# Scores of a later block between the turns and the product: the TensorE order of a windowed attention

### Which function is being tuned?

```python
def windowed_gqa_attention(h, w_qkv, w_o, sink):      # 16 heads of 64, 4 key/value heads, WINDOW = 128
    ...
    def block(args):                                   # one block of 128 queries
        ...
        logits = jnp.einsum('bqkgd,bskd->bkgqs', qi, kb)
        logits = logits - slopes * dist
        logits = jnp.where(valid, logits, -jnp.inf)
        m = jnp.maximum(jnp.max(logits, axis=-1, keepdims=True), sink_l)
        p = jnp.exp(logits - m)
        denom = jnp.sum(p, axis=-1, keepdims=True) + jnp.exp(sink_l - m)
        probs = p / denom
        return jnp.einsum('bkgqs,bskd->bqkgd', probs, vb)
    out = lax.map(block, (qb, jnp.arange(nb)))         # 8 blocks
    return out @ w_o
```

### Which lines change?

The scores of block i+2 are no longer issued ahead of `product(i)`. They are issued inside it, behind the turns of its first two key tiles and ahead of the wait for the output copy and of the first multiplication with v.

```diff
                         turn(0)
                         turn(1)
+                        if i + 2 < NT:
+                            head_scores(i + 2)
                         if i >= 2:
                             pe.wait_ge(oT_ready, n - 1)
                         times_v(0)
...
                     head_scores(1)
                     value_rows(1)
                     for i in range(NT):
-                        if i + 2 < NT:
-                            head_scores(i + 2)
                         if i == 0:
                             pe.wait_ge(v_rows_ready, 2 * g + 2)
                         product(i)
```

### Where does the old version spend its time?

One profiled execution on the slowest core, in us unless ns is written; L12 is line 12 of the kernel. 1 busy time (PEld: TensorE's weight loads), 2 busy tenths in 40 slices (PEclk: granted clock), 3 DMA queues, 4 the chain that ended last, 5 costly groups with the idle time before them and its releaser, 6 DMA issues. The chain is left out here.

```text
span 2608.2 us, 34410 instructions
## 1 busy us (share of the span) xinstructions
PE 2319.6 (89%) x11464; PEld 1756.5 (67%) x11464; DVE 1870.2 (72%) x2461; ACT 1550.6 (59%) x2036; POOL 294.1 (11%) x258
## 2 busy tenths in 40 slices
PE   7899989579999999929999999998966999999991
PEld 6666658457777777627777777776854777777771
DVE  5675572579889889858556676556257889889885
ACT  5554460448777777725555565545044777777872
POOL 0000020012212101030000000003001222211112
PEclk9999999789999999959999999999987999999996
DMA  3013020479999999852000000002146999999985
GB/s 121 25 54 98 24 73 33 172 254 398 399 396 398 401 397 397 325 175 90 25 25 24 24 24 19 5 24 69 36 172 221 395 396 399 403 398 399 404 351 213
DMA packets 129501, 538.48 MB, mean 206 GB/s; under 512 B 23232, under 2 KB 52032, under 8 KB 80288
## 3 DMA queue, kind: packets, MB, share of 16 engines
q1 hardware_dynamic: 110496, 470.62, 47.2%
q0 software_dynamic: 18944, 67.12, 7.3%
HBM read 487.50 MB, written 50.20 MB: 206 GB/s over the span
## 5 line engine op out<-in xcount | busy, mean ns | idle before, releaser
L1519 DVE TENSOR_TENSOR m_lo_gate<-m_raw_gate,m_hi_gate 128x2048 fp32r<-128x2048 f32 x132 | 297.7, 2290 | 93.4 <-ACT m_hi_gate L1514 82.5
L1519 DVE TENSOR_TENSOR m_lo_up<-m_raw_up,m_hi_up 128x2048 fp32r<-128x2048 f32 x128 | 292.4, 2284 | 3.4 <-ACT m_hi_up L1514 3.2
L1514 ACT CAST m_hi_down<-m_raw_down 128x2048 fp32r<-128x2048 f32 x124 | 236.2, 1906 | 87.7 <-PEq L859 43.2
L1519 DVE TENSOR_TENSOR m_lo_down<-m_raw_down,m_hi_down 128x2048 fp32r<-128x2048 f32 x124 | 279.3, 2283 | 4.0 <-ACT m_hi_down L1514 3.8
L1514 ACT CAST m_hi_up<-m_raw_up 128x2048 fp32r<-128x2048 f32 x128 | 244.4, 1911 | 24.2 <-DMA m_raw_up<-in_moe_w_up_dram 24.1
L1514 ACT CAST m_hi_gate<-m_raw_gate 128x2048 fp32r<-128x2048 f32 x132 | 247.0, 1908 | 8.2 <-DMA m_raw_gate<-in_moe_w_gate_dram 8.1
L1633 PE MATMUL m_G<-m_hi_gate,m_x_hi 128*96 128x512 f32 x512 | 204.8, 400 | 16.0 <-DVE m_x_lo L1743 16.0
L1633 PE MATMUL m_U<-m_hi_up,m_x_hi 128*96 128x512 f32 x512 | 205.2, 401 | 0.0
L1634 PE MATMUL m_G<-m_hi_gate,m_x_lo 128*96 128x512 f32 x512 | 204.1, 399 | 0.0
L1635 PE MATMUL m_G<-m_lo_gate,m_x_hi 128*96 128x512 f32 x512 | 202.2, 395 | 0.0
L1634 PE MATMUL m_U<-m_hi_up,m_x_lo 128*96 128x512 f32 x512 | 201.8, 394 | 0.0
(11 more groups left out here) (381 smaller groups left out, 4908.6 us busy)
## 6 DMA issues: line engine op xcount, KB each, us to landing
m_raw_gate<-in_moe_w_gate_dram SPq DMA_DIRECT2D x128, 1024.0 KB, 11.3
m_raw_up<-in_moe_w_up_dram SPq DMA_DIRECT2D x128, 1024.0 KB, 12.7
m_raw_down<-in_moe_w_down_dram SPq DMA_DIRECT2D x124, 1024.0 KB, 11.9
out_rows<-m_y POOLq DMA_DIRECT2D x64, 384.0 KB, 7.8
a1n_rows<-in_diff_w_qkv_dram SPq DMA_DIRECT2D x21, 512.0 KB, 5.4
out_rows<-a0n_gain SPq DMA_DIRECT2D x1, 8064.0 KB, 36.8
x_res<-in_x_dram SPq DMA_DIRECT2D x4, 1024.0 KB, 9.7
a0n_rows<-in_swa_w_o_dram SPq DMA_DIRECT2D x8, 512.0 KB, 3.4
```

Source lines behind the costliest of these rows:

```text
L1514: act.copy(self.hi[w][:, cut], self.raw[w][:, cut]).then_inc(self.hi_done[w], 1)
L1519: eng.tensor_tensor(self.lo[w][:, cut], self.raw[w][:, cut], self.hi[w][:, cut].bitcast(F32), ALU.subtract)\
```

### What were the times without the change?

| what | value |
|---|---|
| median of 3 runs | 2614.51 us (2610.89 to 2615.88) |
| the profiled execution | 2610.06 us |
| its span, first to last instruction | 2608.2 us |
| TensorE busy | 2319.6 us (89%) |
| VectorE busy | 1870.2 us (72%) |
| ScalarE busy | 1550.6 us (59%) |
| mean granted TensorE clock | 0.956 of full |

### What was predicted before the run?

The prediction took TensorE, busy 89% of the span, as the bound, with a TensorE-VectorE loop binding after the change. 5.3 + 0.9 + 4.1 = +10.3 us on 2614.5 gave 2624.8 us, range 2615 to 2632.

### What happened to the run time?

The edit hardly moved the run time (+0.36%).

The median went from 2614.51 us to **2623.66 us** (9 runs each), a ratio of 1.0036 with a 95% interval of 1.0028 to 1.0045. Predicted were 2624.8 us, so slower by 10.3 where 9.2 were measured. The profiled execution after the change has 2622.97 us and a span of 2621.1.

A forecast was written before the change was run, and what follows sets the result against it.

The forecast's parts named there:

- The copy wait: First attention, each round: TensorE idles 0.41 us for ScalarE's copy; covering it leaves TensorE's own work at 5.46 us.
- The round: First attention, middle round: a loop through TensorE and VectorE takes 6.00 us after the change, against 5.87 now.
- hand-over of 0.36: From a finished score matmul to VectorE's masking: 0.35 from the second attention, taken as 0.36 us in the loop.
- A group without the clock: First attention, turns of block 0 to block 7: +1.76 us in each of three groups, +5.3 in all.
- The clock: Group start: turns and scores of block 2 run at TensorE's lower clock; 1.6 us in two groups, 0.9 in a third, +4.1.
- Rival (c): Group start: the clock is back in time, so no clock term; +6.2 us, 2620.7, chance 0.14.
- (d): Wait before block 1's turns, 1.9 us or more: the clock falls again, another 1.6 in three groups; +15.1, 2629.6, chance 0.11.
- The last group: Fourth group, paced by ScalarE, POOL and VectorE: later exponentials of block 2 cost +0.9 us, between 0 and 2.2.
- now this costs nothing: Group start, old order: the lower clock has no price because the product waits for ScalarE anyway.
- (a): First attention rounds: the waits are simply filled and VectorE's loop doesn't bind; -7.3 us, 2607.2, chance 0.06.
- (b): First attention loop: hand-over of 0.20 instead of 0.36 and clock unchanged; +3.8 us, 2618.3, chance 0.12.
- (e): First attention: order doesn't matter because ScalarE or the projections set the group; 2614.5 us, chance 0.03.

The follow-up runs named there:

- with filler: Changed kernel plus 36 identity transposes ahead of the turns of block 0, where TensorE stood still; ratio 1.0027 against the kernel before the change.
- one step further: Changed kernel with the scores moved behind the first multiplication with v; ratio 1.0241 against the kernel before the change.
- kernel before with filler: Kernel before the change plus 14, 12 and 8 identity transposes in TensorE's three idle times at a group's start; ratio 0.9995.

### Why was the prediction right?

**The copy wait was worth little, as said.** TensorE's own work is 5.37 us a round and not 5.46, seen with the shorter VectorE. The copy wait is covered there and pays; here what it gave went into the loop.

**The round: 6.00 forecast, 6.02 measured.** From the turns (259.27) to masking (260.91) are 1.64 us for 0.86 + 0.35 + 0.36; VectorE's 4.33 is 4.33; back it is 265.29 - 265.24 = 0.05 for 0.10. The hand-over of 0.36, taken from the second attention, was right: the head's second matmul starts at 266.40 and streams 0.17, VectorE starts at 266.93. The 0.07 more is in the first matmul behind the turns, 0.26 where I took 0.174. Two runs moved the loop and found it: one turn less gave 5.58, a VectorE shorter by 0.67 gave 5.37, where VectorE's loop and TensorE's own work meet.

**A group without the clock: +1.76 forecast.** With the gap filled the first three groups took 1.64, 1.89 and 1.89 us more than before. The steps after the weight part came as worked out, 6.38, 5.37 and 4.53 us for 6.39, 5.35 and 4.48.

**The clock: 1.6 forecast where it acts, 1.65 measured.** Its three parts are 0.77 for the turns (0.86), 0.39 for the first head (0.3) and 0.48 for three heads at 0.64 (0.5). I charged it as 1.6, 1.6 and 0.9, and it acted in all three groups, so this term was some 0.9 us too small. By the rule of the Trainium skill's "TensorE: Matmul & The Clock Gate", section HAM oscillation, that TensorE pays the change of clock each time it has waited between bursts, 4.8 was the term, and 3 x 1.65 bears it out for this gap. Rival (c) is out. (d) did not happen here: the slow work filled the second wait, which was 0.72 us and not 1.9, and the clock fell once a group. In the last group with filler and one step further it did happen.

**The last group: +0.9 forecast, +0.82 measured, and the fit is luck.** The delay that I forecast came: ScalarE's exponentials of block 2 start at 344.38, 5.80 us behind the turns of block 0, where I had 332.7 - 326.75 = 5.95. But the start became 7.55 us, shorter than the 8.23 of before, and the rounds behind it, 6.52 to 6.55 us where before they were 5.87 to 6.53, took 1.50 back. I had seen neither. Two things lie behind the shorter start. VectorE's normalising of block 1 came out of GpSimd's instruction; VectorE and GpSimd after the change, for the earlier trace rows:

```profile
344.67 1.41 DVE L654 TENSOR_SCALAR a_probs<-a_probs,a_inv 128x384 f32<-128x384 f32 x4
```
```profile
341.53 2.38 POOL L427 TENSOR_TENSOR a0n_lo<-a0n_rows,a0n_hi 128x1024 fp32r<-128x1024 f32 x1 [307.57 <-ACT a0n_hi L423]
```

It takes 1.41 us, not 3.50, and starts 0.8 us after GpSimd's 2.38 are over; at 3.50 the start would by these rows have been some 2 us longer (an estimate). The Trainium skill's "Perfetto Trace Analysis", section Optimizing Scalar/DVE Operations, says that GpSimd and VectorE share a read port and that some VectorE operations hold it alone; the two durations, 3.50 beside GpSimd and 1.41 without it, agree with a shared resource, and no run separated its cause. And the old order lost to the clock there. In it the probabilities of block 1 are ready at 333.02 and its turns start at 334.98, because TensorE's queue is late: its product of block 0 against that of the kernel before with filler,

```profile
330.22 3.53 PE L756 MATMUL a_TO<-a_pT,a_v_rows 128*128 128x512 f32 x4 [2.38 <-ACT a_pT L579]
```
```profile
331.55 1.98 PE L756 MATMUL a_TO<-a_pT,a_v_rows 128*128 128x512 f32 x4 [1.51 <-ACT a_pT L579]
```

is 1.55 us longer, and the start with filler is 6.71, with the normalising at 3.51 us there too. So "now this costs nothing" was true for three groups and wrong for the fourth. That the group ended near +0.9 is a sum of gains and losses of 1 to 2 us that I did not forecast; across the runs, without the one a step further (62.76), it took 43.3 to 47.0 us, and which of these collisions decides each was not tested.

**The sum.** 3 x 1.76 + 0.9 + 4.1 = 10.3; the groups of the two profiled executions give +11.2 and the medians +9.2. The nine times of before spread over 9.0 us and those after over 4.5, so that 10.3 lies 1.1 from the median tests the direction and the rough size; the terms are tested by the rounds, the starts and the groups above. Rivals (a), (b) and (e) are out: rounds over 5.87, a hand-over of 0.36, a time that moved.

### What carries over to other kernels?

- A covered wait is a gain only if what covers it isn't itself waited for. Write down the loop that runs through both engines, with every instruction queued ahead of the one handed over, and compare it with each engine's own work: here 6.0 against 5.37, and the loop won.
- Look at where a loop starts before its steady rounds: one block in six carried most of this loss, and the gap there was also where a gain could be had (-5.2 us), by giving it the product of block 0.
- A stall that costs nothing can hold a clock that costs nothing. Before moving work into or behind a gap, read the granted clock there, and price that work at its lower level.

### What did the hardware show that was not expected?

- The slow stretch does not sit still. In the same kernel, with a start that is the same to 0.1 us in every other respect, TensorE's clock fell ahead of the turns in one group and behind them, in a wait of 1.41 us, in another; the price was nothing or 1.6 us. A single profiled group is not enough to price it.
- With the scores one step further back the clock fell again in several rounds of a group (8.6 to 8.9 us in place of 7.5 between blocks 1 and 4); in the changed kernel it fell once a group.
- 36 transposes of which nobody reads the result made each of three groups 1.65 us shorter. In the fourth, 1.07 us longer, the clock fell one wait later.
